# Index scores placed behind single projection units instead of between weight slabs

**Profiler page.** The page is one execution under the profiler, slowest core; times in us unless marked ns, Lnnn a source line. Parts: engine busy times, 40 slices in busy tenths (PEclk is TensorE's granted clock), DMA queues, the critical chain, the costliest instruction groups (busy, mean ns, idle before and its releaser), DMA issues. The chain is left out here.

```text
span 2474.1 us, 37117 instructions
## 1 busy us (share of the span) xinstructions
PE 2354.4 (95%) x14692; PEld 2199.4 (89%) x14692; DVE 1200.0 (49%) x2105; ACT 704.8 (28%) x1423; POOL 624.3 (25%) x720
## 2 busy tenths in 40 slices
PE   6999999999999999899996999988999999999997
PEld 5989789999999999688886999988899899898996
DVE  4121459999994766145443455245233232332335
ACT  5222432222121232344443432333122121121222
POOL 2442232122322766100000211142212121221213
PEclk8999999999999999899998999998999999999999
DMA  4351112233236342432214543231111111111104
GB/s 154 109 151 53 54 53 93 83 99 97 83 100 189 100 125 81 149 94 74 67 37 138 178 134 101 84 127 61 34 51 42 43 51 34 51 34 51 42 26 153
DMA packets 203702, 215.22 MB, mean 87 GB/s; under 512 B 26288, under 2 KB 183728, under 8 KB 203568
## 3 DMA queue, kind: packets, MB, share of 16 engines
q1 hardware_dynamic: 203568, 213.40, 27.5%
HBM read 153.93 MB, written 59.43 MB: 86 GB/s over the span
## 5 line engine op out<-in xcount | busy, mean ns | idle before, releaser
L190 POOL TENSOR_TENSOR w_lo<-w_raw,w_hi 128x2048 fp32r<-128x2048 f32 (+2 forms) x41 | 171.9, 4192 | 814.5 <-ACT w_hi L183 814.5
L2212 POOL TENSOR_TENSOR w_lo<-w_raw,w_hi 128x2048 fp32r<-128x2048 f32 x31 | 142.9, 4609 | 589.4 <-ACT w_hi L2236 589.4
L203 PE MATMUL ps<-f_hi,w_hi 128*128 128x384 f32 (+1 forms) x768 | 251.2, 327 | 2.4 <-POOL ff_u_lo L2208 2.4
L203 PE MATMUL ps<-f_hi,w_lo 128*128 128x384 f32 (+1 forms) x768 | 251.2, 327 | 0.0
L203 PE MATMUL ps<-f_lo,w_hi 128*128 128x384 f32 (+1 forms) x768 | 251.1, 327 | 0.0
L203 PE MATMUL ps<-w_hi,h_hi 128*128 128x256 f32 (+1 forms) x792 | 227.7, 287 | 7.8 <-PEq L440 4.1
L203 PE MATMUL ps<-h_hi,w_lo 128*128 128x384 f32 x720 | 234.9, 326 | 0.0
L203 PE MATMUL ps<-h_lo,w_hi 128*128 128x384 f32 x720 | 234.8, 326 | 0.0
L203 PE MATMUL ps<-h_hi,w_hi 128*128 128x384 f32 x720 | 234.7, 326 | 0.0
L525 ACT ACTIVATE b_stage<-ps 128x256 f32<-128x256 f32 (+4 forms) x197 | 82.1, 417 | 523.4 <-PE ps L203 523.4
L2289 DVE TENSOR_TENSOR big<-big,ps 128x512 f32<-128x512 f32 x144 | 99.0, 688 | 271.9 <-PE ps L203 271.9
(11 more groups left out here) (217 smaller groups left out, 5445.8 us busy)
## 6 DMA issues: line engine op xcount, KB each, us to landing
w_raw<-in_w_in SPq DMA_DIRECT2D x34, 1024.0 KB, 5.7
w_raw<-in_w_up SPq DMA_DIRECT2D x16, 1024.0 KB, 5.5
w_raw<-in_w_down SPq DMA_DIRECT2D x16, 1024.0 KB, 5.1
gm_gate<-d_gate SPq DMA_DIRECT2D x48, 192.0 KB, 2.5
gm_y_raw<-d_y SPq DMA_DIRECT2D x8, 576.0 KB, 4.8
n_x<-in_x_prompt SPq DMA_DIRECT2D x8, 512.0 KB, 5.1
w_raw<-in_w_mem_kv SPq DMA_DIRECT2D x4, 1024.0 KB, 6.1
w_raw<-in_w_out SPq DMA_DIRECT2D x4, 1024.0 KB, 5.7
```

The lines of the kernel that those rows point to most:

```text
L190: engine.tensor_tensor(g.w_lo[:, s, 0:size], g.w_raw[:, s, 0:size], g.w_hi[:, s, 0:size].bitcast(F32), ALU.subtract).then_inc(g.w_split, 1)
L203: last = pe.matmul(out, left(a, kk), right(b, kk), start=(kk == 0 and n == 0), stop=(kk == k - 1 and n == 2))
L2212: G.tensor_tensor(g.w_lo[:, slot, :], g.w_raw[:, slot, :], g.w_hi[:, slot, :].bitcast(F32), ALU.subtract).then_inc(g.w_split, 1)
```

**Starting point.**

| what | value |
|---|---|
| median of 3 runs | 2475.47 us (2473.74 to 2477.51) |
| the profiled execution's own time / its span | 2475.92 us / 2474.1 us |
| TensorE matmul busy | 2354.4 us (95%) |
| VectorE / ScalarE / GpSimd busy | 1200.0 / 704.8 / 624.3 us |
| mean granted TensorE clock | 0.973 |
| score matmuls (line 686) | 176, first at 211.1 us, last at 345.3 us |
| top-key selection on VectorE | 349.5 us to 764.2 us |

**Reference program.**

```python
a_q, a_k, a_v, i_q, i_k, i_w, ... = jnp.split(h @ w_in, points, axis=-1)
...
dots = jnp.einsum('bqhd,bsd->bqhs', iq, ik).astype(jnp.float32) * (IDX_DIM ** -0.5)
score = jnp.einsum('bqhs,bqh->bqs', jax.nn.relu(dots), iw.astype(jnp.float32)) * (IDX_HEADS ** -0.5)
score = jnp.where(key_ok[None], score, -jnp.inf)
_, sel = lax.top_k(score, topk)
```

**Modification.** The scores are no longer issued after all units of slabs 1 to 4. From slab 1 on, three score units follow each projection unit on TensorE, and three relus follow each eviction on ScalarE, until the 88 are through; that is after 30 units, the third unit of slab 4. VectorE's program, the buffers and the order of the scores are as before.

```diff
@@ block_project, ScalarE
                         nc.scalar.activation(stage[0:r, n % NS, 0:c], g.ps[0:r, n % NB, 0:c],
                                              sl.func).then_inc(staged, 1)
-                    if ix:
-                        index_act(g, ix, act, s)
+                        if ix and s:
+                            index_act(g, ix, act, scores_after(ix, n - first[1]))
@@ block_project, TensorE
                         last.then_inc(full, 1)
+                        if ix and s:
+                            index_scores(g, ix, pe, scores_after(ix, n - first[1]))
                     if ix and s == 0:
                         index_turn(g, ix, pe)
-                    if ix:
-                        index_scores(g, ix, pe, s)
@@
-SCORED_AFTER = {1: [2, 3], 2: [4, 5], 3: [6, 7], 4: [8]}
+SCORES_PER_UNIT = 3
@@
-def index_scores(g, ix, pe, s):
-    for n, (i, h, c, w) in enumerate(ix.units):
-        if i not in SCORED_AFTER.get(s, []):
-            continue
+def scores_after(ix, n):
+    return range(min(SCORES_PER_UNIT * n, len(ix.units)), min(SCORES_PER_UNIT * (n + 1), len(ix.units)))
+
+def index_scores(g, ix, pe, numbers):
+    for n in numbers:
+        i, h, c, w = ix.units[n]
@@
-def index_act(g, ix, act, s):
-    for n, (i, h, c, w) in enumerate(ix.units):
-        if i not in SCORED_AFTER.get(s, []):
-            continue
+def index_act(g, ix, act, numbers):
+    for n in numbers:
+        i, h, c, w = ix.units[n]
```

**Effect.** Change in run time: -0.23%.

The changed kernel takes 2469.51 us (median of 10 runs, 2466.32 to 2472.83) against 2475.17 us before (10 runs, 2473.66 to 2477.51): ratio 0.9977, 95% interval 0.9969 to 0.9986. It is 5.7 us faster, where 22 us were forecast. The profiled execution took 2468.08 us and spans 2466.3 us, 7.8 us less than the one of before.

A forecast was written before the change was run, and what follows sets the result against it. TensorE was taken as the bound, held back in the lumps by relu waits: 27.3 us saved less 4.7 us for new passages is 22.6, rounded down to 22, giving 2453.5 us, range 2445 to 2463.

The forecast's parts named there:

- TensorE is held back by the chain behind the scores: In the four lumps, four banks, ScalarE's relu, three relu buffers and VectorE's add hold TensorE: 67 idle waits, 27.3 us.
- Nearly all of these 27.3 us should come off the time: Score waits on relus in the lumps: with three scores behind each projection unit, nearly all 27.3 us should go.
- A step of one projection unit and three scores takes TensorE 2.9 + 3 x 0.45 = 4.2 us: Interleaved step on TensorE: 2.9 us for the projection unit, 0.45 us for each of three scores, 4.2 us in all.
- 26 more passages at 0.18 us give back 4.7 us: About 26 new passages from projection to score and back, each 0.18 us, the second lump's first-score issue wait: 4.7 us lost.
- Wide scores of the second lump come 0.85 us apart, and its 32 scores cost about 23.0 us: Second lump before the change: wide scores 0.85 us apart, 0.56 us of it waiting; 25.9 us less 2.9 us projection.
- The clock should stay up more steadily, worth a microsecond or so: Granted clock, 0.52 of full in 265 to 270 us before, should stay steadier: worth a microsecond or so.
- VectorE and ScalarE fit into a step: Per 4.2 us step, VectorE needs 2.6 us and ScalarE 2.2 us, or 4.1 us with slab rounding; both fit.
- The selection starts some 45 us sooner and doesn't become the block's end: Index selection on VectorE, followed by 24.93 us idle, starts some 45 us sooner, so the gain lasts to the end.
- Short scores among projections let the clock fall: Strongest way to no gain: fp32 scores among projections lower the clock; 22 us at half clock cancels it, 30 gives 2483.5.

**Why the prediction was wrong, with the direction right.**

**The main cause.** 22 us were forecast and 5.7 us measured. Before, the 88 scores stood in four lumps of 16, 32, 32 and 8 behind the slabs; now they stand in 30 batches, 29 of three scores and one of a single score. The change takes away the waits of TensorE in the lumps and puts most of what it gains back as work of TensorE's own. The scores cost 55.2 us beyond the projection units before and 51.2 us after. Three at a time is an odd number: an even and an odd head lie on the two halves of the partitions and run together, and the third of each batch runs alone at the price of two. With two and four scores in turn, 30 batches on the same units, the kernel was 14.0 us faster than before in place of 5.7 us, and its scores cost 41.1 us. So 10.1 us went to the lone scores. With batches of four that all lie on one half the kernel took 2485.45 us against 2459.59 us in the usual order of heads, with nothing else changed, which shows the pairing directly.

**TensorE is held back by the chain behind the scores.** Right. The waits on relus before the scores (27.3 us) are all gone, and in no profile of an interleaved kernel does more than 0.3 us of such a wait remain in this stretch.

**Nearly all of these 27.3 us should come off the time.** Too large a size. Of these, 24.9 us were idle time of the weight loader, and a loader that waits while the array still streams costs nothing: with four scores at a time it idles 0.24 us ahead of a pair of score matmuls, and the pairs start 0.43 us apart all the same. A passage is TensorE's way from the projection to the scores and back. By the kernels with two and with four at a time (46.5 and 38.7 us for 44 and 22 passages) paired scores alone cost 30.9 us, and four passages 1.4 us. The lumps cost 55.2 us, so what could be won from the waits was 55.2 - 32.3 = 22.9 us, 4.4 us less.

**A step of one projection unit and three scores takes TensorE 2.9 + 3 x 0.45 = 4.2 us.** The step that failed. Such a step with three scores of 512 keys took 2.88 + 2.10 = 4.98 us. The 0.45 us was the spacing of scores that follow one another in a lump, where every one has a partner; it isn't the price of one score, which is 0.853 us alone and 0.427 us in a pair. The price of lone scores, 10.1 us, was nowhere in the sum.

**26 more passages at 0.18 us give back 4.7 us.** Present, but half the size. A passage costs 0.355 us by 22 of them more between twos and fours, and about 0.41 us by the constant of the batch costs: 26 x 0.355 = 9.2 us, 4.5 us more than said. What was read, 0.18 us ahead of the first score, is the way in alone. In a batch of three scores with 256 keys the way in takes 0.19 us (the first score 0.21 us behind the last projection matmul in place of 0.12, the second pair of score matmuls 0.10 us late), and the way back as much again: 0.09 us from the end of the last score matmul, if that takes the 0.21 us at which these matmuls follow one another, to the next projection matmul, and 0.23 us in place of 0.12 to the one after. The next projection load isn't fetched ahead while the last score runs.

In sum, 22.6 forecast less 4.4, 10.1 and 4.5 leaves 3.6 us, against 4.1 us in the traces.

The Trainium skill, "TensorEngine Tiling (Array Packing)", section "Tiling Modes", Key Properties, states that different tiles can execute LdWeights and Matmul in parallel, and that a change of tiling mode drains TensorE. The traces agree with the first: scores on different halves start 0.01 us apart (260.84 and 260.85 us), those on the same half 0.86 us apart. With the second they are in keeping: the projection load behind a batch comes only when the last score's columns are through. But no run took the change of mode away by itself, so it is not shown that a drain makes up the 0.355 us.

A passage of this kind in the timeline of the changed kernel, a batch with 256 keys between two projection units (the six score matmuls start at 252.59, 252.59, 252.91, 252.91, 253.12 and 253.34 us):

```profile
252.38 0.28 PE L203 MATMUL ps<-w_hi,h_lo 128*128 128x256 f32 x1
252.59 1.13 PE L690 MATMUL ps<-ix_kT,ix_qT 64*128 64x256 f32 x6
253.64 0.39 PE L203 MATMUL ps<-w_hi,h_hi 128*128 128x256 f32 x1
253.87 0.28 PE L203 MATMUL ps<-w_lo,h_hi 128*128 128x256 f32 x1
```

**Wide scores of the second lump come 0.85 us apart, and its 32 scores cost about 23.0 us.** Both were misread in the profile of before, though neither is a term of the sum:

```profile
246.31 4.40 PE L686 MATMUL ps<-ix_kT,ix_qT 64*128 64x512 f32 x18
251.05 0.48 PE L686 MATMUL ps<-ix_kT,ix_qT 64*128 64x128 f32 x2 [0.33 <-ACT ix_relu L698]
251.90 0.48 PE L686 MATMUL ps<-ix_kT,ix_qT 64*128 64x128 f32 x2 [0.37 <-ACT ix_relu L698]
252.76 1.02 PE L686 MATMUL ps<-ix_kT,ix_qT 64*128 64x128 f32 x4 [0.37 <-ACT ix_relu L698]
```

The score that waits at 251.90 us has 128 keys. The eight wide ones that open the lump (16 of the 18 matmuls of the first row) came under 0.49 us apart, from 246.31 us to the next score at 250.19 us; 0.85 us is the pace of VectorE's wide adds, which free the buffers one by one. And the 32 scores cost 20.9 us: the eviction behind the lump came late because its projection unit ran at half clock.

**The clock should stay up more steadily, worth a microsecond or so.** Right in direction: 1.00 of full between 185 and 350 us in the profile after, 0.96 before. The same projection units took 103.1 us after and 106.4 us before, 3.3 us less in this pair of profiles. Of this, about 2.1 us lie in the unit behind the second lump: from its second matmul to its end it took 4.9 us in place of 2.8 us. The half clock at 183 us appears again in a profile with twos and fours in turn, so that part is chance from run to run. This and the 4.1 us are within 2 us of the 5.7 us between the medians.

**VectorE and ScalarE fit into a step.** Right: the relus of a batch were done well before the next one. **The selection starts some 45 us sooner and doesn't become the block's end.** Right in the second half: VectorE idles 42.62 us behind it, up from 24.93 us. But it started only 25.6 us sooner, at 323.9 us in place of 349.5 us.

**Short scores among projections let the clock fall**, the way in which the gain could have been lost, didn't come: the clock was at 2.4 GHz from 185 to 350 us.

Left open: what a passage is made of, as change of the matmul's shape and of its data type always went together, and why four at a time was not faster in its median than two and four in turn, though its score cost is 2.4 us lower. Four runs each, over 4.6 and 5.9 us, don't resolve that. The clock may have a part in it: the fastest run with fours, which is the profiled one, took 2454.04 us at a mean granted clock of 0.977, the other three 2459.4 to 2460.0 us at 0.973 to 0.974.

**What to carry to other kernels.**

When an idle engine is to be filled with small pieces of other work, price a piece by what it costs alone and by what the engine pays for turning to it and back, not by its spacing in a dense row. Matmuls over 64 partitions like these should be dealt out in even numbers, with neighbours on different halves: here twos and fours in turn gained 14.0 us where threes gained 5.7 us, and the wrong order of heads cost 26 us. And the idle time of the weight loader isn't the idle time of the array; count from matmul to matmul.

**What the runs showed of the hardware.**

- Two fp32 matmuls of 512 columns on different halves of the partitions ran together and took 0.43 us; on the same half they followed one another at 0.43 us each. A score is two such matmuls, so it took 0.853 us alone and 0.427 us in a pair. Batches of two, three and four such scores lasted 1.06, 1.91 and 1.92 us. No flag in the program asks for it, only the partitions of the operands.
- Going from 128-row fp32r projections to 64-row fp32 scores and back cost 0.36 to 0.41 us for each round trip. The loader's idle behind the last score was longer, 0.76 us with 512 keys and 0.33 us with 256, as the last load comes ahead of the last score matmul and the idle time holds that matmul too. The profile lists it as "issue", at times under the name of an event that had long passed.
- The clock stayed at full with 64-row scores among the projections (1.00 from 185 to 350 us), and in the profile of before it was at half from 255 to 258 us within the second lump and again at its end (0.52 in 265 to 270 us). TensorE had been idle before several scores there, 0.33 to 0.37 us each between 251 and 255 us. No run shows that these waits made the clock fall.
